# The high form of the gated mixer's weights: a rounding transfer from memory in place of a ScalarE copy

**Trace summary.** One profiled execution on the slowest core, in us unless ns is written; L12 is line 12 of the kernel. 1 busy time (PEld: TensorE's weight loads), 2 busy tenths in 40 slices (PEclk: granted clock), 3 DMA queues, 4 the chain that ended last, 5 costly groups with the idle time before them and its releaser, 6 DMA issues.

```text
span 1336.9 us, 26135 instructions
## 1 busy us (share of the span) xinstructions
PE 1308.7 (98%) x10430; PEld 1220.3 (91%) x10430; DVE 785.6 (59%) x1511; ACT 534.8 (40%) x968; POOL 193.3 (14%) x270
## 2 busy tenths in 40 slices
PE   8999999999999999999999999999999999999997
PEld 6789877788898998998999999999999999999997
DVE  3534432676554646956954653667556488697465
ACT  3433431555333524534533331324344354454354
POOL 4200063881310200000000210002101000000000
PEclk9999999999999999999999999999999999999999
DMA  9977788214664446354252332213223313314232
GB/s 334 380 235 256 244 267 276 96 64 168 212 221 158 158 158 197 119 189 158 95 172 66 95 95 64 68 64 95 95 64 111 95 63 100 120 65 127 88 133 99
DMA packets 128833, 195.97 MB, mean 147 GB/s; under 512 B 5884, under 2 KB 104713, under 8 KB 125652
## 3 DMA queue, kind: packets, MB, share of 16 engines
q1 hardware_dynamic: 112004, 122.83, 28.4%
q0 software_dynamic: 16720, 71.64, 15.2%
HBM read 189.82 MB, written 4.62 MB: 145 GB/s over the span
## 4 chain that ended last, share of the span: by engine, by line
PE 89%; DVE 4%; DMA 2%; issue 2%; ACT 1%; POOL 1%; SPq 0%; POOLq 0%; DVEq 0%; ACTq 0%
PE gemm L2012 62%; PE gemm L2470 11%; PE gemm L2441 3%; PE aux_ps L2047 2%; PE gemm L2168 2%; DMA raw_panels<-in_w_in_ab 1%; PE stat_ps L2180 1%; PE aux_ps L2216 1%; PE stat_ps L2358 1%; ACT P L1021 1%; PE stat_ps L2116 1%; DVE w_lo L1637 1%; DMA ada_w<-in_w_ada 1%; PE aux_ps L2097 1%; DMA v_third<-in_cache_v 1%
## 5 line engine op out<-in xcount | busy, mean ns | idle before, releaser
L2012 PE MATMUL gemm<-h_split,w_hi 128*128 128x272 f32 (+1 forms) x3328 | 569.7, 293 | 3.8 <-DVE w_lo L1194 1.8
L2012 PEld LDWEIGHTS gemm<-h_split,w_hi 128*128 128x128 f32 x3328 | 470.7, 189 | 42.9 <-issue 37.0
L2012 PE MATMUL gemm<-h_split,w_lo 128*128 128x272 f32 (+1 forms) x1664 | 346.4, 289 | 0.0
L2012 PEld LDWEIGHTS gemm<-h_split,w_lo 128*128 128x128 f32 x1664 | 263.0, 188 | 0.0
L1194 DVE TENSOR_TENSOR w_lo<-raw_panels,w_hi 128x1024 fp32r<-128x1024 f32 x160 | 195.0, 1222 | 110.2 <-ACT w_hi L692 109.0
L692 ACT ACTIVATE w_hi<-raw_panels 128x1024 fp32r<-128x1024 f32 x160 | 167.6, 1052 | 177.4 <-PE gemm L2012 145.7
L2012 PE MATMUL gemm<-hid_split,w_hi 128*128 128x272 f32 x1024 | 170.6, 288 | 0.0
L2012 PEld LDWEIGHTS gemm<-hid_split,w_hi 128*128 128x128 f32 x1024 | 144.7, 188 | 0.0
L2012 PE MATMUL gemm<-hid_split,w_lo 128*128 128x272 f32 x512 | 105.8, 288 | 0.0
L2470 PE MATMUL gemm<-hid_t,w_hi 128*128 128x272 f32 x512 | 97.9, 288 | 0.5 <-DVE c_sum L1736 0.4
L2470 PEld LDWEIGHTS gemm<-hid_t,w_hi 128*128 128x128 f32 x512 | 80.1, 188 | 1.2 <-issue 1.2
(11 more groups left out here) (356 smaller groups left out, 1837.7 us busy)
## 6 DMA issues: line engine op xcount, KB each, us to landing
raw_panels<-in_w_ff SPq DMA_DIRECT2D x68, 1024.0 KB, 5.4
ada_w<-in_w_ada POOLq DMA_DIRECT2D x36, 1024.0 KB, 5.4
kv_ring<-in_cache_k SPq DMA_DIRECT2D x64, 256.0 KB, 3.5
raw_panels<-in_w_in_ab SPq DMA_DIRECT2D x12, 1024.0 KB, 12.2
kv_ring<-in_cache_v POOLq DMA_DIRECT2D x36, 256.0 KB, 4.4
raw_panels<-in_w_in_c SPq DMA_DIRECT2D x8, 1024.0 KB, 5.5
v_third<-in_cache_v POOLq DMA_DIRECT2D x28, 256.0 KB, 5.3
ada_first<-in_w_ada POOLq DMA_DIRECT2D x8, 512.0 KB, 12.3
```

The costliest lines, as they stand in the source:

```text
L2012: ins = mm(G[slot][:, 512 - T0W * (1 - half):512 + (T0W + rows) * half], w[:, s, k, :], rhs(k, part, T0W * half, T0W + rows * half), start ...
```

**Old kernel.**

- time, two runs: 1335.43 and 1334.72 us, median 1335.08 us
- span of the profiled execution: 1336.9 us
- TensorE matmuls: busy 1308.7 us (98%)
- VectorE: 785.6 us (59%)
- ScalarE: 534.8 us (40%)
- GpSimd: 193.3 us (14%)
- ScalarE copies to `w_hi` (line 692): 160 of 1052 ns, 167.6 us
- VectorE subtractions to `w_lo` (line 1194): 160 of 1222 ns, 195.0 us

**Reference program.**

```python
def chunk_gmlp(h, w_in, g_v, w_s, b_s, w_out):          # w_in 1024 x 2048, w_out 1024 x 1024
    u, v = jnp.split(h @ w_in, 2, axis=-1)
    v = rms_norm(v, g_v)
    ...
    s = jnp.einsum('gts,bnsgd->bntgd', ws, vr) + jnp.swapaxes(b_s[:, :L], 0, 1)[:, :, None]
    return (u * s.reshape(B, T, C_WIDTH)) @ w_out, v

def trunk(...):
    for layer in range(DEPTH):
        ...
        x = x + g1[:, None, :] * mix                     # mix is chunk_gmlp's result in layer 1
        h = modulate(rms_norm(x, norm_g[layer, 1]), sh2, sc2)
        x = x + g2[:, None, :] * (jnp.square(jax.nn.relu(h @ w_ff1[layer])) @ w_ff2[layer])
```

**Change tried.** For units 96 to 119 ScalarE no longer writes `w_hi`. GpSimd issues a transfer for each, from the weights in memory straight to `w_hi`, which rounds from float32 to fp32r on the way. The raw panels are still loaded, since the subtraction reads them. GpSimd issues each transfer once the slot is free, in its own order of instructions, among its additions of squares. VectorE waits for the transfer and the raw panel in place of ScalarE's copy; ScalarE makes up the count of copies in one step at unit 119.

```diff
@@ -234,6 +234,7 @@
         st_in, gm_in, ws_in = sem("st_in"), sem("gm_in"), sem("ws_in")
 
         pg_in = [sem(f"pg_in{i}") for i in range(8)]
+        hi_cast, HI_CAST0 = ada0_in[4:8], 32
         vq_in = [sem("vq_in0"), sem("vq_in1"), sem("vq_in2")]
         page_free, v_used = sem("page_free"), sem("v_used")
         q_rdy, kt_act, kt_dve, s_pe = sem("q_rdy"), sem("kt_act"), sem("kt_dve"), sem("s_pe")
@@ -667,11 +668,25 @@
             pool.dma_start(gv_row[:, :], a["g_v"].broadcast_to([128, D])).then_inc(gm_in, 16)
             pool.dma_start(bs_row[:, :, :].rearrange("p g t -> p (g t)"),
                            a["b_s"].rearrange("l g t -> l (g t)").broadcast_to([128, D])).then_inc(gm_in, 16)
+            def cast_hi(t):
+
+                view, c0 = ((panel["in_c"], (D + 128 * (t - T_C)) % (2 * D)) if t < T_OUTC else (panel["out_c"], 128 * (t - T_OUTC)))
+                pool.wait_ge(unit_done, UD0 + t - 3)
+                pool.dma_start(w_hi[:, t % 4, :, :], view[:, :, c0:c0 + 128]).then_inc(hi_cast[t % 4], 16)
+
             for m in range(1, 7):
                 add_squares(norm[2], m)
+                if m >= 4:
+                    cast_hi(T_C + m - 4)
+            for t in range(T_C + 3, T_C + 12):
+                cast_hi(t)
             pool.wait_ge(v_dve, 5)
             pool.dma_start(out["cv_sample"][0].rearrange("b t n -> (b t) n"), vns[:, :]).then_inc(out_done, 16)
+            for t in range(T_C + 12, T_C + 20):
+                cast_hi(t)
             for m in range(1, 7):
+                if m < 5:
+                    cast_hi(T_OUTC + 3 + m)
                 add_squares(norm[3], m)
             norm_apply(3)
             pool.wait_ge(v_dve, 5)
@@ -686,6 +701,10 @@
             def split_hi(u):
 
                 q, s = u
+                if isinstance(q, int) and T_C <= 4 * q + s < T_FF1:
+                    if 4 * q + s == T_FF1 - 1:
+                        act.sem_inc(hi_done, T_FF1 - T_C)
+                    return
                 act.wait_ge(raw_in[(s // 2) % 2], 16 * q + 16)
                 if not (isinstance(q, int) and 4 * q + s < 4):
                     act.wait_ge(unit_done, UD0 + 4 * q + s - 3)
@@ -1189,7 +1208,11 @@
 
             def split_lo(u):
                 q, s = u
-                dve.wait_ge(hi_done, 4 * q + s + 1)
+                if isinstance(q, int) and T_C <= 4 * q + s < T_FF1:
+                    dve.wait_ge(hi_cast[s], HI_CAST0 + 16 * (q - T_C // 4 + 1))
+                    dve.wait_ge(raw_in[(s // 2) % 2], 16 * q + 16)
+                else:
+                    dve.wait_ge(hi_done, 4 * q + s + 1)
 
                 V.tensor_tensor(w_lo[:, s, :, :], raw[:, (s // 2) % 2, :, 128 * (s % 2):128 * (s % 2) + 128],
                                 w_hi[:, s, :, :].bitcast(f32), ALU.subtract).then_inc(lo_done, 1)
```

**Effect.** New time over old: 1.0159, so slower.

The kernel became slower: 1357.05 us (1356.36 to 1357.73, 2 runs) against 1335.08 us, a ratio of 1.0159 with a 95% interval of 1.0138 to 1.0179.

A forecast was written before the change was run, and what follows sets the result against it. The prediction took TensorE to bound the kernel. Losses of 10 to 12.5 us at the mixer's first units and 11 to 14 us at its output units, less about 1 us, led to 1360 us, range 1346 to 1378.

The forecast's parts named there:

- TensorE bounds the stretch: Ahead of the mixer, TensorE was taken as the bound, busy for 37.80 of 37.80 us.
- ScalarE's relief: Taking 24 copies off ScalarE, which is not on TensorE's path, was to return perhaps 1 us.
- a transfer lands in about the time of the plain one of its size: The nearest transfer in the trace, 512 KB from GpSimd, took 0.91 us to issue and 4.9 us to land.
- the loop turns in 10.8 to 11.7 us: At both ends, subtraction, residual, square, addition and next transfer form a closed loop, against 6.03 us of a unit.
- the upper bound: The loop's longer time, 11.7 us, with 5.8 us for a transfer's issue and landing.
- the two ends (the mixer's first units and its output units) lose 21 to 26 us: Mixer's first units were to lose 10 to 12.5 us, its output units 11 to 14 us.
- elsewhere the transfers fit in a unit of 6.03 us and the PSUM slots hide VectorE: Where GpSimd only waits for a free slot, a transfer fits in one unit; PSUM's two slots hide the later subtraction.
- its own sum of 20 to 25 us: Losses at the mixer's first and output units, 21 to 26 us, less about 1 us for ScalarE's copies.

**Why the prediction was right, and by which errors its sum came out.**

The main cause of the 22 us: at the mixer's first and at its output units, seven of the new transfers were issued behind GpSimd's additions of squares, and this closed a loop. A transfer waits for an addition, the addition for ScalarE's square, the square for VectorE's residual, and the residual for the low weights that need the transfer before it. One turn took 9.41 us, while TensorE needs 6.03 us for a unit. With the 24 transfers kept and those seven issued ahead of the additions the kernel took 1340.4 us in place of 1357.05; with those seven alone, in the order of the change, it took 1354.65. The kernel before took 1335.81 us beside these runs.

- *That TensorE bounds the stretch and ScalarE's relief is worth perhaps 1 us: the first right, the second open.* With all 24 copies off ScalarE and no new wait left, the kernel took 1335.45 us against 1335.81 for the kernel before, a ratio of 1.0001 (0.9983 to 1.0019). No gain shows, but the interval is wider than 1 us.
- *That a transfer lands in about the time of the plain one of its size, 4.9 us: right for most.* The median was 4.7 us; the slowest took 7.4 us. The Trainium skill says in "DMA: Bandwidth & Descriptors", section "SWDGE vs HWDGE vs iDMA", that a transfer that converts can be issued only from GpSimd, and that a float32r destination always converts. By that the transfers could not have left GpSimd's queue, only changed their place in it; no run here tried another queue.
- *That the loop turns in 10.8 to 11.7 us, 5 to 6 us over a unit: right in kind, too long in size.* It turned in 9.41 us, 3.4 us over. The addition took 1.35 us and not 2.25, because VectorE now stood still beside it (the section on the hardware shows both), and from the issue to VectorE's start it was 4.60 us: the landing already counts from the issue, which the upper bound had added once more.
- *That the two ends (the mixer's first units and its output units) lose 21 to 26 us: too much.* TensorE's waits there were 5.4 and 6.4 us, 11.8 in all. The shorter turn explains most of that: an excess of 3.4 us in place of 5 to 6 makes about 15 us of the sum (an estimate, in proportion); the rest is open. Yet 17.6 us were lost there, since after some of the waits TensorE ran at 1.2 GHz for a while, which the sum had left out. Four matmuls in a row, 0.67 us at 774.13 (granted clock 1.00 from 770 to 775), took 1.13 us at 780.97 (0.78 from 780 to 785).
- *That elsewhere the transfers fit in a unit of 6.03 us and the PSUM slots hide VectorE: wrong at one place.* Halfway through the mixer's input units TensorE turns v from columns to rows, and before that VectorE scales v part by part. VectorE took the low weights of the unit three ahead before the last part of v, and the turn waits for that part and for `ws_blk` behind it. The transfer of those weights was the slowest of the 24: issued at 830.03 us, 0.55 us ahead of a raw panel of 1 MB, it landed after 7.4 us. VectorE's timeline after the change, ahead of the wait of TensorE that ended at 840.63:

```profile
837.48 1.22 DVE L1217 TENSOR_TENSOR w_lo<-raw_panels,w_hi 128x1024 fp32r<-128x1024 f32 x1 [5.63 <-DMA w_hi<-in_w_in_c]
838.63 0.72 DVE L1957 TENSOR_TENSOR v_T<-gemm,rstd_c 128x544 f32<-128x544 f32 x1
...
840.08 0.41 DVE L1966 TENSOR_TENSOR ws_blk<-aux_ps,blk_mask 32x256 f32<-32x256 f32 x1
```

  VectorE stood 5.63 us before a transfer whose result is needed only two units later, and so the part of v that TensorE was about to ask for came late: 4.1 us in the traces, a wait and the slow clock behind it. Landed in the median 4.7 us, the transfer would have been there 2.7 us sooner, and VectorE done with the low weights before the unit ended at 837.4 (an estimate). Moving that one low form behind `ws_blk`, on top of the other order on GpSimd, took the kernel from 1340.4 to 1335.45 us, though the same transfer then took 7.9 us.

What this leaves: the forecast of 25 us, the upper end of its own sum of 20 to 25 us, stands against 22 measured; it holds by its mechanism, and its closeness is partly luck. TensorE's waits at the two ends were about half of what was summed, and the clock and the turn of v made up the rest. New waits were 14.5 us in all, 2.7 us of them at the turn, and 21.7 us were lost. That the clock accounts for the 7.2 us between is read from the granted clock, by which 6.8 us are missing; no run changed the clock alone.

**What to carry to other kernels.**

Before a step is moved to another engine or a queue, write down what stands ahead of it in that engine's order and follow it back: if it comes back to the step's own consumer, the latency is paid in every turn, however much slack each wait has by itself. Here the same 24 transfers cost 22 us or nothing that could be measured, by the place of eight instructions (seven transfers and one subtraction). And where a short copy on an engine with time to spare becomes a long transfer, the engine that waits for it should first do all that others ask for sooner. Waits of VectorE that end before TensorE asks are free: with GpSimd's order changed VectorE still waited 46.9 us for transfers, and TensorE's only new wait was 2.8 us at the turn of v.

**What the runs showed of the hardware.**

- A rounding transfer of 512 KB in runs of 512 B landed in the time of a plain one (4.7 us against 4.9 us, medians of 24 and of one), with 0.87 to 0.93 us of issue. The four that were issued within 0.6 us of a raw panel of 1 MB took 6.8 to 7.4 us.
- GpSimd's addition of two tiles of 128 x 544 took 2.25 us in the kernel before, with VectorE at work beside it, and 1.35 us after the change, where VectorE was waiting. VectorE's subtraction of two such tiles (`h_split`) shows the same from the other side:

```profile
951.67 2.26 POOL L507 TENSOR_TENSOR ssq<-ssq,sq 128x544 f32<-128x544 f32 x1 [7.23 <-ACT sq L870]
```

```profile
949.31 0.72 DVE L1314 TENSOR_TENSOR h_split<-uu,h_split 128x544 fp32r<-128x544 f32 x1
...
951.50 1.22 DVE L1217 TENSOR_TENSOR w_lo<-raw_panels,w_hi 128x1024 fp32r<-128x1024 f32 x1
952.63 1.88 DVE L1314 TENSOR_TENSOR h_split<-uu,h_split 128x544 fp32r<-128x544 f32 x1
```

  Alone it took 0.72 us, beside the addition at 951.67 it took 1.88 us. The subtraction `w_lo` that had started at 951.50, ahead of the addition, kept its 1.22 us. So of each overlapping pair the one that started second took longer: the addition behind `w_lo`, `h_split` behind the addition. The Trainium skill has this in "SBUF — State Buffer", section "Who interferes with whom": a VectorE instruction with two inputs in SBUF contends with a GpSimd instruction that reads SBUF. The traces agree: 1.35 us became 2.25 us, and 0.72 us became 1.88 us. An engine's row in a busy trace is then not its time alone.
- Four of TensorE's six waits (1.82, 3.59, 3.22 and 3.27 us) were followed by a stretch at 1.2 GHz (a granted clock of 0.66 to 0.90 over 5 us), the other two (1.46 and 1.66 us) were not (1.00). 14.5 us of new waits became 21.7 us lost, about half as much again.
